# A mixer rebuilt: half-size weight granules, residuals on one engine, the convolution's input first

## What was changed

- Granules of 128 x 1024 instead of 128 x 2048 (86 of them), a ring of six, five buffers each of high halves and residuals, split four granules ahead. VectorE makes every residual; GpSimd makes none.
- The order of the blocks: the convolution's input comes first, in two blocks that each carry half of its value and half of its gate; the 16 gate columns of the mLSTM ride with the key-value block instead of being a block of their own; branch c's output product comes before those of a and b.
- The convolution's taps are put down in halves (two of four channel groups), one or two halves after each granule.
- The norms of the attention heads: ScalarE squares straight from PSUM, the q norm becomes the scale of the softmax's exponential, the gains are folded into the rotary tables and into one scale at a copy, and the value columns stay where they are.
- Attention heads go in pairs; the softmax's division moves behind the product with the values.
- Each small step is attached to a fixed granule, in one of two places behind it.

```diff
-        ring = sb("mix_ring", [P, 3, 2048])
-        st = Stream(ctx, nc, "mix", ring[:, :, :], 3, 2)
+        ring = sb("mix_ring", [P, 6, GRAN])
+        st = Stream(ctx, nc, "mix", ring[:, :, :], 5, 5, GRAN)
...
-            blocks[name] = [(st.add([(0, per, n, chunks(w, k, per, n0, n))], k in by_dve), k, per, n)
+            for k in ks or range(0, k_chunks, 2):
+                nk = min(2, k_chunks - k)
+                granules.append((st.add([(0, nk, n, chunks(w, k, nk, n0, n))], True), k, nk, n))
...
+        put("v", 2, "kmul")
+        spacing = (0, 1, 3, 4, 5)
+        for w in range(C_HEADS // 2):
+            for s, off in enumerate(spacing):
+                put("v", 3, f"c{s + 1}", w, 6 * w + off)
+                if s in (1, 4):
+                    put("v", 3, f"c{s + 1}b", w, 6 * w + off, second=True)
+        for h in range(A_HEADS):
+            for s, off in enumerate(spacing):
+                put("gt0", 1, f"m{s + 1}", h, 6 * h + off)
+                if s in (0, 3, 4):
+                    put("gt0", 1, f"m{s + 1}b", h, 6 * h + off, second=True)
...
+        for g, (name, i) in enumerate(slots):
+            steps.append(("gran", (name, i)))
+            if i == len(blocks[name]) - 1:
+                steps.append(("evac", name))
+            steps += first_parts[g]
+            if g + LOOK < n_gran:
+                steps.append(("split", g + LOOK))
+            steps += second_parts[g]
+            crowded = any(what in ("m2", "qrope", "kss", "kmul") for what, _ in first_parts[g] + second_parts[g])
+            for _ in range(0 if g < TAPS0 else 1 if crowded or g < TAPS1 else 2):
+                if half_taps[0] or half_taps[1]:
+                    ahead = g < TAPS1 or len(half_taps[0]) >= len(half_taps[1])
+                    steps.append(half_taps[0 if half_taps[0] and ahead else 1].pop(0))
...
-                elif what == "c2b":
+                elif what == "c4":
                     dve.wait_ge(cexp_ready, v + 1)
-                    link(dve.reciprocal(csm[:, 1, :], csm[:, 0, :]))
-                    for t in range(T):
-                        ins = dve.tensor_scalar(pr[:, t, :], pr[:, t, :], csm[:, 1, t:t + 1], None, ALU.mult)
-                    ins.then_inc(pr_ready, 1)
+                    link(dve.reciprocal(csm[:, 1, :, :], csm[:, 0, :, :]))
+                    dve.wait_ge(co_ps, v + 1)
+                    dve.tensor_tensor(otok[:, :, :, :], ps[:, SC, 0:SEQ].rearrange("p (t j d) -> p t j d", t=T, j=2),
+                                      csm[:, 1, :, :].unsqueeze(3).to_broadcast([P, T, 2, C_V]), ALU.mult).then_inc(otok_ready, 1)
```

More of the change, by code:

```diff
@@ L30 @@
 BANK = 512
+GRAN = 1024
 A_HEADS, A_DIM = 4, 128
@@ L88, with __init__ @@
 class Stream:
-    def __init__(self, ctx, nc, name, ring, hi_bufs, lo_bufs):
+    def __init__(self, ctx, nc, name, ring, hi_bufs, lo_bufs, width=2048):
+        self.width = width
         self.ring, self.slots, self.hi_bufs, self.lo_bufs = ring, ring.shape[1], hi_bufs, lo_bufs
@@ new lines, in mixer @@
+        w_in = I["w_in"][0]
+        half_w = B_W // 2
+        for j in range(2):
+            blocks[f"u{j}"] = [(st.add([(0, 2, half_w, chunks(w_in, k, 2, Z_UA + j * half_w, half_w)),
+                                        (half_w, 2, half_w, chunks(w_in, k, 2, Z_UG + j * half_w, half_w))], True, BANK), k, 2, BANK)
+                               for k in range(0, DC, 2)]
+        N_CKV = C_KVR + C_ROPE
+        blocks["ckvg"] = [(st.add([(0, 2, N_CKV, chunks(w_in, k, 2, Z_CKV, N_CKV)),
+                                   (N_CKV, 2, 4 * A_HEADS, chunks(w_in, k, 2, Z_G, 4 * A_HEADS))], True, N_CKV + 4 * A_HEADS),
+                           k, 2, N_CKV + 4 * A_HEADS) for k in range(0, DC, 2)]
@@ L301, in mixer @@
+        dense("cq", w_in, DC, Z_CQ, C_QR)
+        dense("q", w_in, DC, Z_Q, A_W)
+        dense("uq0", I["w_uq"][0], C_QR // P, 0, 384)
+        dense("k", w_in, DC, Z_K, A_W)
+        dense("uq1", I["w_uq"][0], C_QR // P, 384, 384)
+        dense("ukv0", I["w_ukv"][0], C_KVR // P, 0, 512)
+        dense("o", w_in, DC, Z_O, A_W)
+        dense("ukv1", I["w_ukv"][0], C_KVR // P, 512, 512)
+        dense("v", w_in, DC, Z_V, A_W)
         for j in range(6):
-            dense(f"gt{j}", w_in, DC, 4, Z_GTS + j * 512, 512)
@@ L303, in mixer @@
-        for br, w in (("a", I["w_a_out"][0]), ("b", I["w_b_out"][0]), ("c", I["w_c_out"][0])):
+            dense(f"gt{j}", w_in, DC, Z_GTS + j * 512, 512)
+        for br, w in (("c", I["w_c_out"][0]), ("a", I["w_a_out"][0]), ("b", I["w_b_out"][0])):
             for h in range(2):
-                dense(f"y{br}{h}", w, 4, 4, h * 512, 512)
-        for h in range(2):
-            dense(f"out{h}", I["w_out"][0], DC, 4, h * 512, 512)
+                dense(f"y{br}{h}", w, 4, h * 512, 512)
+        for ks in ((0, 2), (4, 6)):
+            for h in range(2):
+                dense(f"out{h}", I["w_out"][0], DC, h * 512, 512, ks)
@@ L404, in mixer @@
+        merged_ready, mturn_ps, x1_ready = (sem(s) for s in ("merged_ready", "mturn_ps", "x1_ready"))
         m.mixer_sems = range(st.landed[0].num, x1_ready.num + 1)
-        steps = []
[L410 to L466, removed]
-            steps += c_now[:1] + m_now[:1] + c_now[1:]
-            if ends is not None:
-                split_after(ends[0], ends[1])
-            if i >= TAP_START and taps:
-                steps.append(taps.pop(0))
-            steps += m_now[1:]
@@ L473, in mixer, with put @@
-        gran("out0", ("mturn", 1))
-        gran("out1")
+        slots = [(name, i) for name in order for i in range(len(blocks[name]))]
+        slots.sort(key=lambda s: blocks[s[0]][s[1]][0])
+        at_slot = {s: g for g, s in enumerate(slots)}
+        assert [blocks[name][i][0] for name, i in slots] == list(range(n_gran))
+        first_parts = {g: [] for g in range(n_gran)}
+        second_parts = {g: [] for g in range(n_gran)}
+        def put(name, i, what, v=0, off=0, second=False):
+            (second_parts if second else first_parts)[at_slot[name, i] + off].append((what, v))
@@ new lines, in mixer @@
+        put("u1", 1, "uturn", 0)
+        put("ckvg", 1, "uturn", 1)
+        put("cq", 0, "gate1")
+        put("cq", 1, "gate1b")
+        put("cq", 1, "krope", second=True)
+        put("cq", 2, "gate2")
+        put("cq", 3, "gate3")
+        put("q", 0, "cnorm", second=True)
+        put("q", 1, "cturn")
+        put("k", 0, "qss", 0, second=True)
+        put("ukv0", 0, "qss", 1, second=True)
+        put("o", 0, "qrope", second=True)
+        put("v", 0, "kss", second=True)
+        put("v", 2, "kmul")
@@ new lines, in mixer @@
+        put("yc0", 1, "b1")
+        put("yc0", 1, "b2")
+        put("yc1", 0, "b3")
+        put("yc1", 1, "b4")
+        put("yb1", 0, "mturn", 0)
+        put("out0", 1, "mturn", 1)
+        LOOK = 4
+        TAPS0, TAPS1, TAPS2 = at_slot["u1", 2], at_slot["ckvg", 2], at_slot["v", 2]
+        half_taps = [[("conv", (half, tap)) for tap in range(B_TAPS)] for half in range(2)]
+        steps = []
+        for g, (name, i) in enumerate(slots):
[11 more added lines that the diff above has]
+                    steps.append(half_taps[0 if half_taps[0] and ahead else 1].pop(0))
@@ L476, in mixer @@
+        assert not half_taps[0] and not half_taps[1]
         parity = {name: i % 2 for i, name in enumerate(order)}
@@ L482, in last_gran @@
             return blocks[name][-1][0]
-        by_dve = {"g"} | {f"y{b}{h}" for b in "abc" for h in range(2)} | {"out0", "out1"}
+        by_dve = {f"y{b}{h}" for b in "abc" for h in range(2)} | {"out0", "out1"}
         evac_at, na, nd = {}, 0, 0
@@ L500, in cslot, with two @@
             return ps[:, (SA, SA, SC, SC, SD)[c], (c % 2) * SEQ:(c % 2 + 1) * SEQ]
-        gran_steps = [blocks[v[0]][v[1]][0] for s, v in steps if s == "gran" and (v[2] is None or v[2][0] == 0)]
-        assert gran_steps == list(range(n_gran))
         def sq(t):
             return slice(t * P, (t + 1) * P)
+        def two(bank):
+            return ps[:, bank:bank + 2, :]
         block = ctx.enter_context(nc.Block())
@@ L545, in _ @@
                     st.split_hi(act, v)
-                elif what == "evac" and v not in by_dve and v != "ua":
+                elif what == "evac" and v not in by_dve:
                     b = zbanks(v)
@@ new lines, in _ @@
+                        w = C_QR if v == "cq" else N_CKV
+                        for t in range(T):
+                            if v == "ckvg":
+                                act.activation(amatT[:, t, 0:C_ROPE], ps[:, b[t], C_KVR:N_CKV], ACT.Square,
+                                               scale=m.rstd[:, t:t + 1], accum_out=krss[:, t:t + 1])
+                            ins = act.activation(dst[:, t, :], ps[:, b[t], 0:w], ACT.Copy, scale=m.rstd[:, t:t + 1])
+                        ins.then_inc(z_act, 1)
+                    elif v[:2] == "uq":
+                        hs = slice(4 * int(v[2]), 4 * int(v[2]) + 4)
```

(114 more changed lines are left out.)

380 lines of the change are left out of this document (172 added, 208 removed).

## The computation

```python
xn = _rmsnorm(x, norm_g)
z = xn @ w_in                                   # (256, 1024) @ (1024, 6832)
a_q, a_k, a_v, a_o, a_g, b_glu, c_q, c_kv, c_kr, gts = jnp.split(z, IN_OFFSETS, axis=-1)
# a: mLSTM over 4 heads of 128, forward and backward, from a_q, a_k, a_v and the gates a_g
h = _rmsnorm(h_fw + h_bw, a_norm_g) * sigmoid(a_o);            y_a = h @ w_a_out
# b: gated convolution of 31 taps over the tokens, 512 channels
u = u_a * sigmoid(u_g);  u = conv31(u) + conv_b
u = silu(_layernorm(u, conv_ln_g, conv_ln_b));                 y_b = u @ w_b_out
# c: attention over 8 heads of 64 + 32 (rotary), low-rank q and kv
qh = (_rmsnorm(c_q, cq_norm_g) @ w_uq).reshape(B, S, 8, 96)
kv = (_rmsnorm(c_kv, ckv_norm_g) @ w_ukv).reshape(B, S, 8, 128)
qh = _rope_tail(_rmsnorm(qh, q_norm_g));  kh = _rope_tail(_rmsnorm(concat(k_nope, c_kr), k_norm_g))
y_c = attention(qh, kh, v_c) @ w_c_out
merged = g_0 * y_a + g_1 * y_b + g_2 * y_c      # g = sigmoid(gts)
x = x + merged @ w_out
```

## Baseline

| | before |
|---|---|
| median of 3 runs | 1668.15 us (1668.13 to 1668.47) |
| the profiled execution | 1667.3 us, span 1665.5 us |
| PE (TensorE) busy | 1345.1 us, 81% |
| DVE (VectorE) busy | 547.2 us, 33% |
| ACT (ScalarE) busy | 512.5 us, 31% |
| POOL (GpSimd) busy | 365.4 us, 22% |
| HBM read | 445.10 MB, 268 GB/s over the span |

### One profiled run, no edit

How to read it: one execution, slowest core, us unless ns; L and a number is a source line. 1 busy time by engine, 2 the same in 40 slices (tenths; PEclk the granted TensorE clock), 3 DMA queues, 4 the chain that set the end, 5 groups by cost and what they waited for, 6 DMA issues and landing times. The chain is left out here.

```text
span 1665.5 us, 17908 instructions
## 1 busy us (share of the span) xinstructions
PE 1345.1 (81%) x7080; PEld 863.4 (52%) x7080; DVE 547.2 (33%) x864; ACT 512.5 (31%) x733; POOL 365.4 (22%) x163
## 2 busy tenths in 40 slices
PE   7976878887866666666666666599999999999998
PEld 7855666674212221222122222277888878778886
DVE  3588876633000000000000000154333453744343
ACT  5523444431100000000000000153544365753433
POOL 0373344630000000000000000074323235222321
PEclk9987999998978888999999999999999999999999
DMA  6432333459999999999999999964565645446550
GB/s 219 149 129 76 101 102 97 149 224 377 426 426 426 427 426 426 426 427 426 426 426 426 426 426 426 410 220 141 185 195 179 198 148 186 130 132 197 178 187 26
DMA packets 119915, 446.73 MB, mean 268 GB/s; under 512 B 7864, under 2 KB 56376, under 8 KB 95296
## 3 DMA queue, kind: packets, MB, share of 16 engines
q1 hardware_dynamic: 118240, 445.29, 69.4%
q10 hardware_dynamic: 1632, 0.88, 0.2%
HBM read 445.10 MB, written 1.05 MB: 268 GB/s over the span
## 5 line engine op out<-in xcount | busy, mean ns | idle before, releaser
L1326 PE MATMUL ps<-sb_e_ring,sb_hT 128*32 128x512 f32 x768 | 197.5, 680 | 64.2 <-DMA sb_e_ring<-w_e_down 63.3
L1311 PE MATMUL ps<-sb_e_ring,sb_consts 128*32 128x384 f32 x1024 | 102.0, 522 | 121.0 <-DMA sb_e_ring<-w_e_up 121.0
L162 PE MATMUL ps<-net_whi,sb_xhi 128*128 128x512 f32 x480 | 190.8, 397 | 4.2 <-DVE sb_xlo L235 3.3
L164 PE MATMUL ps<-net_whi,sb_xlo 128*128 128x512 f32 x480 | 187.6, 391 | 0.0
L163 PE MATMUL ps<-net_wlo,sb_xhi 128*128 128x512 f32 x480 | 187.4, 390 | 0.0
L150 POOL TENSOR_TENSOR mix_wlo<-sb_mix_ring,mix_whi 128x2048 fp32r<-128x2048 f32 (+2 forms) x33 | 146.4, 4439 | 147.0 <-ACT mix_whi L140 94.1
L1326 PEld LDWEIGHTS ps<-sb_e_ring,sb_hT 128*32 128x32 f32 x768 | 49.9, 123 | 201.7 <-issue 188.4
L1253 ACT ACTIVATE sb_xs<-ps 128x512 f32<-128x512 f32 x16 | 9.6, 597 | 457.7 <-PE ps L1326 457.7
L1414 POOL COPY sb_hotgs<-sb_xs 128x256 f32 (+1 forms) x16 | 6.4, 402 | 628.7 <-PE ps L1311 611.8
L1695 ACT ACTIVATE net_whi<-sb_ring 128x2048 fp32r<-128x2048 f32 x64 | 122.4, 1915 | 64.3 <-PE ps L164 62.1
L1708 POOL TENSOR_TENSOR net_wlo<-sb_ring,net_whi 128x2048 fp32r<-128x2048 f32 x20 | 92.2, 4611 | 215.7 <-ACT net_whi L1695 215.7
(11 more groups left out here) (334 smaller groups left out, 2120.4 us busy)
## 6 DMA issues: line engine op xcount, KB each, us to landing
sb_ring<-w_e_gate SPq DMA_DIRECT2D x64, 1536.0 KB, 38.3
sb_e_ring<-w_e_up SPq DMA_DIRECT2D x64, 1536.0 KB, 39.1
sb_e_ring<-w_e_down SPq DMA_DIRECT2D x32, 3072.0 KB, 37.0
sb_ring<-ffn_w_gu SPq DMA_DIRECT2D x88, 512.0 KB, 4.8
sb_mix_ring<-w_in SPq DMA_DIRECT2D x24, 1024.0 KB, 5.1
sb_ring<-ffn_w_down SPq DMA_DIRECT2D x22, 1024.0 KB, 4.9
sb_ring<-a_w_in SPq DMA_DIRECT2D x8, 1024.0 KB, 17.3
sb_ring<-kv_w SPq DMA_DIRECT2D x8, 1024.0 KB, 5.2
```

What stands on the lines that cost most here:

```text
L162: pe.matmul(out, hi, whi, start=start, stop=False)
L164: return pe.matmul(out, lo, whi, start=False, stop=stop)
L1311: mm = pe.matmul(ps[j * CAP:(j + 1) * CAP, GATE if i < 4 else UP, 0:FJ], xgs[:, k, :], place(i)[:, q * E_FF + j * FJ:q * E_FF + (j + 1) * FJ],
L1326: mm = pe.matmul(ps[j * CAP:(j + 1) * CAP, DOWN[h], :], hT[:, b, j * CAP:(j + 1) * CAP], place(i)[:, q, b * D + h * BANK:b * D + (h + 1) * ...
```

## On the chip

New time over old: 0.9626, so faster.

The kernel after takes 1605.97 us (1604.28 to 1606.20, 4 runs) against 1668.14 us for the kernel before in the same comparison: a ratio of 0.9626, 95% interval 0.9610 to 0.9643, or 62 us less.

A forecast was written before the change was run, and what follows sets the result against it. VectorE was not the bound overall, but the pace through the convolution. Mixer: 13 us start, 224 dense, 45 short, 25 VectorE's pace, 15 chains and clock, 322 against 365, 43 less; 1,625 us, 8 in 10 between 1,603 and 1,648.

The forecast's parts named there:

- VectorE's pace: Mixer, through the convolution: a granule costs VectorE 3.4 us against TensorE's 2.8, adding 25 us to the mixer.
- the dense products: Mixer, TensorE: 1,020 full-width products starting every 0.23 us, 235 us before; 224 us in the sum for the kernel after.
- Whatever the mixer gains reaches the end whole: Expert stage behind the mixer: at 98% of the DMA engines' time, its length set by bytes, so the mixer's gain stays.
- About 80 us are gaps and time at the lower level of the clock: Mixer before, 362 us: about 80 us are TensorE's gaps and time at 1.2 instead of 2.4 GHz.
- the short ones: Mixer, TensorE: some 300 short matmuls at about 0.15 us each, 45 us.
- The 48 gate products: Mixer, TensorE: 48 products of 16 columns are removed, about 10 us.
- VectorE is held up while GpSimd works: Convolution: taps of 256 columns take 682 ns because GpSimd works; 120 taps should give back about 35 us.
- the yardstick: Another 256-column step taking 351 ns, against which the convolution tap's 682 ns was compared to size the hold-up.
- The moved residuals cost 73 us: Mixer, VectorE: 63,744 residual columns moved from GpSimd, at 1.14 ns each, add 73 us.
- the folded norms and other held steps: Mixer, VectorE: folded head norms and other held steps give back 70 us, leaving VectorE about 210 us of work.
- chains and clock: Mixer, TensorE: 15 us in the forecast sum for chains and clock.
- Slower, if residuals are held behind waits for the heads: Mixer: taps not speeding up and residuals held in VectorE's fixed order give about 1,690 us; chance of slower 0.07.

## Afterwards

### Why the prediction was right, and which of its terms were off

The forecast was 1,625 us, in a range of 1,603 to 1,648, from a mixer of 322 instead of 365 us. Measured were 1606.0 us and a mixer of 301 us. The direction, the place and the mechanism held; the size came out 62 us instead of 43 us, 3 us inside the low edge of the range. The terms that were too large were VectorE's pace (25 us, where 2 us were lost) and the dense products (224 us, where it was 214); waits and clock were put too low.

**The main cause.** TensorE's products were held up by VectorE and GpSimd, and about half of that was the residuals on GpSimd. While GpSimd made one, some VectorE steps stood still (seven of the convolution's 120 tap steps, 27.7 us together, and four of eight additions), and what TensorE needed from either engine came late. With the residuals moved to VectorE and the granules halved, and the old order kept, the kernel took 1638.5 us instead of 1666.8 us, 28 us less; with the residuals given back to GpSimd in the rebuilt mixer it took 1635.9 us, 30 us more than the 1606.0 us of the whole change. It needs both parts in the old order: the move alone brought 8 us, the small granules alone 4 us. Of the rest, spreading the heads' norms over five granules brought 7 us (1631.6 us), letting the gate columns ride with another block 9 us (1622.3 us). From there to the whole change it is 16 us more, and TensorE's waits fall by 14.5 us in that step. Taking back the division's new place alone cost 12 us (1618.2 us). The new order of the blocks and the heads in pairs were not tried by themselves, so how the last 16 us divide stays open.

**"Whatever the mixer gains reaches the end whole."** Right. The mixer ended 64.0 us earlier, and the rest of the program took 1298.9 and 1299.6 us.

**"About 80 us are gaps and time at the lower level of the clock."** Right in kind, somewhat low: TensorE's listed waits were 65.9 us and the lower level lost about 29 us, 95 us together. They went to 28.5 us of waits and, with the mean granted clock rising from 0.92 to 0.97, about 9 us. The Trainium skill, "TensorE: Matmul & The Clock Gate", section "HAM oscillation — how this bites in real kernels", says of waits for DMA between stretches of products that they can put the clock back to its lower level each time; here the waits were for other engines. The trace agrees: in the kernel with small granules and all residuals on VectorE, a wait of 15.5 us was followed by products that started 0.43 us apart, and then by products 0.23 us apart.

**"1,020 full-width products at 0.23 us, of which 224 us are left; 45 us for the short ones."** The short ones were right, the full-width ones miscounted. Of the 1,020 only 840 have 512 columns; 84 have 384, 48 have 288 and 48 are the 16 gate columns. Products of 384 columns start 0.17 us apart, as here in the kernel after:

```profile
44.00 0.33 PE L169 MATMUL ps<-mix_whi,sb_xhi 128*128 128x384 f32 x1
44.17 0.33 PE L170 MATMUL ps<-mix_wlo,sb_xhi 128*128 128x384 f32 x1
```

With 840 at 0.23 us, 84 at 0.17 us and 48 of now 304 columns at 0.14 us, the dense work after is about 214 us, 10 less than forecast. The short ones behind the first product are 64 of 256 columns, 0.23 us each, and 272 narrower ones, about 0.11 us each: 44 us. The 48 gate products, put at 10 us, took 5.8 us in the trace before, and leaving them out brought 9 us in the kernel with the norms spread.

**"VectorE is held up while GpSimd works; 120 taps give back about 35 us."** The mechanism is shown, the size was off. The taps (the steps of the convolution) fell from 682 to 477 ns on average and gave 23 us (73.6 to 50.3 us). The step that failed was the yardstick: 351 ns belongs to another operation of the same width with only one tile as input, and none of its 16 steps ran beside a residual of GpSimd. A tap that is not held takes 477 to 479 ns, and 113 of the 120 already did. Steps with two tiles in SBUF lost most: the addition of 512 columns took 2242 ns before, 688 ns after, 2440 ns with GpSimd's residuals put back, while those with one operand in PSUM took 677 to 684 ns on average in all three. The Trainium skill, "SBUF — State Buffer", section "Who interferes with whom", states it as a lock: an instruction of VectorE with two SBUF inputs contends with one of GpSimd that reads SBUF, and one of VectorE in a two-port mode with any of GpSimd; whichever issues first has the shared ports for the whole instruction, and the other is blocked. The trace agrees for two inputs: the held taps took up to 4.9 us and ended 0.28 us behind a GpSimd residual. A step of 128 x 2 on one SBUF tile was held too, 1370 ns on average before and 170 ns once VectorE made all residuals; whether it ran in a two-port mode no run here shows.

**"The moved residuals cost 73 us, the folded norms and other held steps give back 70, VectorE has about 210 us."** Right in the total, in part by luck: the residuals' time on VectorE rose by 76.5 us (18.0 to 94.5 us), and VectorE was busy 209.9 us, but the taps gave 23 us instead of 35, and the norms and other steps 83 us instead of 70. The residual of 2048 columns took GpSimd 4701 ns, and one of the same form in the second block takes VectorE 2295 ns in the profile before. The Trainium skill, "GPSIMD Engine Reference", section "Elementwise — side-by-side cycle accounting", gives 4497 and 2293 ns for an addition of that size, so the trace agrees within 5%.

**"25 us for VectorE's pace through the convolution."** This was the term that failed most. The forecast had a granule cost VectorE 3.4 us there, against 2.8 us for TensorE. Measured, one residual and the four tap steps behind it took 2.72 us, from one residual's start to the next:

```profile
113.85 1.22 DVE L157 TENSOR_TENSOR mix_wlo<-sb_mix_ring,mix_whi 128x1024 fp32r<-128x1024 f32 x1
114.99 1.66 DVE L1007 SCALAR_TENSOR_TENSOR sb_conv<-sb_ring,sb_cols,sb_conv 128x256 f32<-128x256 f32 x4
116.57 1.22 DVE L157 TENSOR_TENSOR mix_wlo<-sb_mix_ring,mix_whi 128x1024 fp32r<-128x1024 f32 x1
```

Twelve products of TensorE, 0.227 us apart, take the same 2.72 us. So VectorE was full, busy 24.96 and 24.93 us of two stretches of 25 us from 75 us on, but it kept up: there TensorE waited only 1.6 us for residuals.

**"15 us for chains and clock."** About 27 us. The lower level of the clock lost about 9 us. The other waits behind the first product sum to 18 us, the longest of them 6.4 us ahead of the first pair of heads: the transposes there need keys scaled by VectorE, which got the norms from GpSimd at 128.1 us and was done at 129.99 us; TensorE went on at 130.10 us. The sum as it came out, an estimate from these figures: 12 us to the first product, 214 dense, 44 short, 2 for VectorE's pace, 27 for chains and clock, 299 of the 302.6 us.

**"Slower, if residuals are held behind waits for the heads."** The hold is real, and it is why the move alone brought only 8 us: TensorE then waited 18.7 us for a single residual, the longest wait of that mixer. But the taps sped up even there, to 479 ns, and VectorE was busy 228 us instead of 239 us.

### What to carry to other kernels

When a step that touches only SBUF takes three times as long on average as its twin that reads PSUM, list its single instructions beside those of GpSimd: here most were short, and a few stood still for as long as a GpSimd instruction ran. Moving an elementwise job from GpSimd to VectorE made VectorE less busy here, 228 instead of 239 us by that alone and 210 us in the whole change (the time that a step stands still counts as busy). Such a move wants small granules and several buffers with it, because the job then stands in one queue with everything else: alone it brought 8 us, with both 28 us (which of the two does it was not tried). Where engines run in order, also look for long lumps and waits in the list of a supplying engine: what stands behind them, not what stands in them, is what the fast engine waits for.

### What the runs showed of the hardware that had not been expected

- A held step of VectorE ends a fixed time behind the GpSimd instruction that held it: 0.28 us for each of the seven held taps and 0.55 us for each of the four held additions before, with residuals of GpSimd of about 4.7 us. With GpSimd's residuals back in granules of 1024 columns (2486 ns each) no addition escaped: the eight took 1.4 to 2.9 us, against 0.69 us without.
- Where the clock falls with a wait, the wait costs more than itself: putting the division back added 7 us of waits in TensorE's list, and the mixer grew by 12.9 us (302.6 to 315.5 us), with the mean granted clock going from 0.97 to 0.95. Not every wait does: with one granule less between two steps, four waits of about 1.1 us came at the transposes, and the clock stayed at 0.97.
- Products of 16 columns are not much cheaper than those of 288: in the kernel with small granules and all residuals on VectorE they started 0.11 us apart, the others 0.13 us.
